# The last product of a two-block transformer, w_down_2, as seven block products in place of eight

**Profiler page.** How to read it: one execution, slowest core, us unless ns; L and a number is a source line. 1 busy time by engine, 2 the same in 40 slices (tenths; PEclk the granted TensorE clock), 3 DMA queues, 4 the chain that set the end, 5 groups by cost and what they waited for, 6 DMA issues and landing times.

```text
span 1583.9 us, 19578 instructions
## 1 busy us (share of the span) xinstructions
PE 1571.2 (99%) x7591; PEld 1297.3 (82%) x7591; DVE 773.7 (49%) x1111; ACT 503.1 (32%) x750; POOL 709.4 (45%) x273
## 2 busy tenths in 40 slices
PE   9999999999999999999999999999999999999998
PEld 6887788888888988888888887886788988888886
DVE  5901589910165566666103489987673331023203
ACT  3012211210024443443224335237643432124312
POOL 5875189678771344545433002421142244344451
PEclk9999999999999999999999999999999999999999
DMA  6242032232324233332233131331134122223221
GB/s 226 80 133 80 1 111 82 80 122 91 106 98 116 80 107 93 92 106 88 98 106 115 56 106 57 103 80 28 28 107 133 54 91 95 106 83 104 106 89 71
DMA packets 123286, 147.00 MB, mean 93 GB/s; under 512 B 5144, under 2 KB 98376, under 8 KB 123209
## 3 DMA queue, kind: packets, MB, share of 16 engines
q1 hardware_dynamic: 121334, 141.05, 27.8%
q10 hardware_dynamic: 1874, 4.85, 1.0%
HBM read 143.79 MB, written 2.10 MB: 92 GB/s over the span
## 4 chain that ended last, share of the span: by engine, by line
PE 94%; POOL 2%; issue 1%; ACT 1%; DVE 1%; DMA 1%; DVEq 0%; SPq 0%; POOLq 0%; ACTq 0%
PE ps L669 29%; PE ps L670 29%; PE ps L671 29%; PE ps L824 3%; PE ps L899 2%; PE ps L1066 1%; POOL w_lo L622 1%; PE ps L887 1%; PE ps L1083 1%; POOL w_hi L617 1%; PE ps L958 1%; PE ps L920 0%; DMA raw<-in_w_up 0%; POOL spare_lo_out L622 0%; ACT probs_b L1420 0%
## 5 line engine op out<-in xcount | busy, mean ns | idle before, releaser
L622 POOL TENSOR_TENSOR w_lo<-raw,w_hi 128x1024 fp32r<-128x1024 f32 x224 | 558.3, 2513 | 707.6 <-ACT w_hi L1131 704.8
L669 PE MATMUL ps<-hT_hi,w_hi 128*128 128x512 f32 (+1 forms) x928 | 356.2, 384 | 0.8 <-POOL w_lo L622 0.5
L670 PE MATMUL ps<-hT_lo,w_hi 128*128 128x512 f32 (+1 forms) x928 | 354.8, 382 | 0.0
L671 PE MATMUL ps<-hT_hi,w_lo 128*128 128x512 f32 (+1 forms) x928 | 354.8, 382 | 0.0
L1131 ACT ACTIVATE w_hi<-raw 128x2048 fp32r<-128x2048 f32 (+1 forms) x87 | 165.0, 1896 | 241.3 <-PE ps L669 210.8
L669 PEld LDWEIGHTS ps<-hT_hi,w_hi 128*128 128x128 f32 x928 | 174.7, 188 | 37.2 <-issue 2.3
L671 PEld LDWEIGHTS ps<-hT_hi,w_lo 128*128 128x128 f32 x928 | 174.7, 188 | 33.9
L670 PEld LDWEIGHTS ps<-hT_lo,w_hi 128*128 128x128 f32 x928 | 174.8, 188 | 33.3
L617 POOL TENSOR_TENSOR w_hi<-raw,cells 128x2048 fp32r<-128x2048 f32 x35 | 129.6, 3703 | 126.3 <-PE ps L669 125.2
L671 PE MATMUL ps<-w_hi,f_lo 128*128 128x512 f32 x400 | 155.6, 389 | 0.0
L669 PE MATMUL ps<-w_hi,f_hi 128*128 128x512 f32 x400 | 155.6, 389 | 0.0
(11 more groups left out here) (316 smaller groups left out, 2185.7 us busy)
## 6 DMA issues: line engine op xcount, KB each, us to landing
raw<-in_w_in SPq DMA_DIRECT2D x86, 512.0 KB, 4.6
raw<-in_w_up SPq DMA_DIRECT2D x76, 512.0 KB, 4.6
raw<-in_w_down SPq DMA_DIRECT2D x54, 512.0 KB, 4.2
raw<-in_w_out SPq DMA_DIRECT2D x16, 512.0 KB, 4.3
raw<-in_w_ret_o SPq DMA_DIRECT2D x8, 512.0 KB, 4.1
raw<-in_w_sgu_o SPq DMA_DIRECT2D x8, 512.0 KB, 4.0
x<-in_x SPq DMA_DIRECT2D x4, 512.0 KB, 6.1
raw<-in_w_branch_b SPq DMA_DIRECT2D x4, 512.0 KB, 6.0
```

The lines of the kernel that those rows point to most:

```text
L622: nc.gpsimd.tensor_tensor(lo[:, c], raw[:, s, c], hi[:, c].bitcast(f32), ALU.subtract).then_inc(unit_split, 1)
L669: first = nc.tensor.matmul(dst, a_hi, b_hi, start=start, stop=False)
L670: nc.tensor.matmul(dst, a_hi, b_lo, start=False, stop=False)
L671: return first, nc.tensor.matmul(dst, a_lo, b_hi, start=False, stop=stop)
```

**Starting point.**

| | before |
|---|---|
| median of 3 runs | 1584.16 us (1584.10 to 1584.23) |
| span of the profiled execution | 1583.9 us |
| TensorE matmul busy | 1571.2 us (99%) |
| VectorE busy | 773.7 us (49%) |
| ScalarE busy | 503.1 us (32%) |
| GpSimd busy | 709.4 us (45%) |
| DMA | 147.00 MB, mean 93 GB/s |

**Computes.**

```python
h2 = rmsnorm(x, mlp_norm_w[l])
u = jax.nn.relu(jnp.einsum('bld,df->blf', h2, w_up[l]))
x = x + jnp.einsum('blf,fd->bld', u * u, w_down[l])
...
return rmsnorm(x, final_norm_w)
```

**Patch.** The hidden units are taken in four groups of 1024, and the product of each group with its 1024 rows of w_down_2 is cut into blocks: tokens in two halves, rows in two halves, columns in two halves. Seven products of sums of blocks (24 matmuls each) give what eight gave. The names are those of the code: A11, A12, A21, A22 are the blocks of the hidden units, B11, B12, B21, B22 those of the weights; S1 to S4 and T1 to T4 are their sums and differences, all made by VectorE in float32 before the split. Products share PSUM banks ("chains"), and after each product the banks are added to x. The order is A11 B11, A12 B21, S1 T1, S2 T2, S3 T3, S4 B22, A22 T4. GpSimd makes the low part of all weights but those of S1 T1, which VectorE makes. There are now five raw buffers and three slots for split weights, each a whole unit or block of 128 x 2048, and every low part of a block of tokens is made once for each product. The units of w_up_2 are worked two groups ahead of the groups of w_down_2; at the end two groups of seven products follow each other. The final norm is written out for the new order of the last products. The core of the diff:

```diff
+PRODUCTS = ("A11 B11", "A12 B21", "S1 T1", "S2 T2", "S3 T3", "S4 B22", "A22 T4")
+LOADS = ("B11", "B21", "B12", "B22")
+CHAIN = {0: "a", 1: "b", 2: "c", 3: "a", 4: "a", 5: "c", 6: "a"}
+OPENS = (0, 1, 2)
+TO_X = ((0, 0), (0, 0), (2, 1), (0, 1), (2, 1), (0, 1), (2, 0))
+VECTOR_LOW = 2
+def second_mlp():
+    up = [[("up", q, j) for j in range(4)] for q in range(FF2_Q)]
+    down = [[("down", q, n) for n in range(7)] for q in range(FF2_Q)]
+    out = up[0][2:] + up[1]
+    for q in range(2, FF2_Q):
+        out += down[q - 2] + up[q]
+    return out + down[FF2_Q - 2] + down[FF2_Q - 1]
...
+RAW_SLOTS, W_SLOTS, A_SLOTS = 5, 3, 3
...
+HELD = {"B11": "B11", "B21": "B21", "B12": "B12", "B22": "B22", "T1": "B11", "T2": "B11", "T3": "B12", "T4": "B21"}
+ADDS = ("T1", "T2", "T3", "T4")
+TOKEN_SUMS = ("S3", "S1", "S2", "S4")
...
+def tail_banks():
+    out = []
+    for kind, q, j in STREAM:
+        for k in range(2):
+            if kind == "up":
+                out.append(2 + (2 * j + k) % 4)
+            else:
+                out.append({"a": 6 * (q % 2), "b": 2, "c": 4}[CHAIN[j]] + k)
+    return out
...
-            split_all(U0["up2_0"] + 2, JOINT["down2_1"])
-            for u in range(JOINT["down2_1"], N_UNITS):
-                split(u)
+            for v in range(len(STREAM)):
+                if low_count(v)[0]:
+                    continue
+                hi, lo = tail_slot(v)
+                pool.wait_ge(tail_hi, v + 1)
+                nc.gpsimd.tensor_tensor(lo[:, 0:UNIT // 2], tail_raw_of(v)[:, 0:UNIT // 2],
+                                        hi[:, 0:UNIT // 2].bitcast(f32), ALU.subtract)
+                nc.gpsimd.tensor_tensor(lo[:, UNIT // 2:UNIT], tail_raw_of(v)[:, UNIT // 2:UNIT],
+                                        hi[:, UNIT // 2:UNIT].bitcast(f32), ALU.subtract).then_inc(tail_low[0], 1)
...
+            def claim_tail(e):
+                b = TAIL_BANK[e]
+                if b in TAIL_BANK[:e]:
+                    pe.wait_ge(tail_taken, max(n for n in range(e) if TAIL_BANK[n] == b) + 1)
+                else:
+                    pe.wait_ge(evacuated[b], BANK.count(b))
+                return ps[:, b, :]
...
+            def down2_product(v, q, n):
+                hi, lo = [w.rearrange("p (k n) -> p k n", k=4) for w in tail_slot(v)]
+                s = (7 * q + n) % A_SLOTS
+                await_low(pe, v)
+                pe.wait_ge(a_lo_made, 7 * q + n + 1)
+                for t in range(2):
+                    dst = claim_tail(2 * v + t)
+                    tok = slice(t * P, (t + 1) * P)
+                    for kk in range(4):
+                        first, last = three(dst, a_hi[:, s, kk, tok], a_lo[:, s, kk, tok], hi[:, kk, :], lo[:, kk, :],
+                                            n in OPENS and kk == 0, kk == 3, n not in OPENS)
+                        if t == 0 and kk == 0:
+                            first.then_inc(tail_started, 1)
+                    last.then_inc(tail_ready, 1)
...
+            def tail_high(v):
+                kind, q, j = STREAM[v]
+                if kind == "up":
+                    await_loaded(act, kind, q, j)
+                else:
+                    w = PRODUCTS[j].split()[1]
+                    if w[0] == "B":
+                        await_loaded(act, kind, q, w)
+                    else:
+                        act.wait_ge(weights_added, 4 * q + ADDS.index(w) + 1)
+                if v < 2:
+                    act.wait_ge(unit_started, U0["up2"] + 1)
+                else:
+                    act.wait_ge(tail_started, v - 1)
+                nc.scalar.activation(tail_slot(v)[0], tail_raw_of(v), ACT.Copy).then_inc(tail_hi, 1)
+            def token_high(v):
+                kind, q, n = STREAM[v]
+                a_n = 7 * q + n
+                name = PRODUCTS[n].split()[0]
+                if name[0] == "A":
+                    act.wait_ge(squared, 8 * q + 8)
+                else:
+                    act.wait_ge(tokens_added, 4 * q + TOKEN_SUMS.index(name) + 1)
+                if a_n >= A_SLOTS:
+                    before = START[(a_n - A_SLOTS) // 7] + (a_n - A_SLOTS) % 7
+                    act.wait_ge(tail_started, before + 2)
+                else:
+                    act.wait_ge(tail_started, 1)
+                nc.scalar.activation(a_hi[:, a_n % A_SLOTS, :, :], tokens_of(q, name), ACT.Copy).then_inc(a_hi_made, 1)
...
+            N = len(STREAM)
+            for at_v in range(N):
+                if at_v:
+                    square(at_v - 1, 1)
+                if at_v + 2 < N:
+                    tail_high(at_v + 2)
+                    if STREAM[at_v + 2][0] == "down":
+                        token_high(at_v + 2)
+                square(at_v, 0)
...
+            def take(v, k):
+                kind, q, j = STREAM[v]
+                e = 2 * v + k
+                if kind == "up":
+                    c = 2 * j + k
+                    if q >= 2 and c == 0:
+                        dve.wait_ge(a_lo_made, 7 * (q - 1))
+                    dve.wait_ge(tail_ready, e + 1)
+                    V.tensor_scalar(f2[q % 2][:, c, :], ps[:, TAIL_BANK[e], :], 0.0, None,
+                                    ALU.max).then_inc(tail_taken, 1)
+                else:
+                    first, half = TO_X[j]
+                    row = x[:, first + k, half * S:half * S + S]
+                    dve.wait_ge(tail_taken, e)
+                    dve.wait_ge(tail_ready, e + 1)
+                    V.tensor_tensor(row, ps[:, TAIL_BANK[e], :], row, ALU.add).then_inc(tail_taken, 1)
+            def raw_part(q, name):
+                return tail_raw[PLACE["down", q, HELD[name]]]
+            def weight_sum(q, name):
+                out = raw_part(q, name)
+                if name == "T1":
+                    await_loaded(dve, "down", q, "B11")
+                    await_loaded(dve, "down", q, "B12")
+                    await_low(dve, START[q])
+                    made = V.tensor_tensor(out, raw_part(q, "B12"), out, ALU.subtract)
+                elif name == "T2":
+                    await_loaded(dve, "down", q, "B22")
+                    await_low(dve, START[q] + 2)
+                    made = V.tensor_tensor(out, raw_part(q, "B22"), out, ALU.subtract)
+                elif name == "T3":
+                    await_loaded(dve, "down", q, "B22")
+                    dve.wait_ge(weights_added, 4 * q + 1)
+                    made = V.tensor_tensor(out, raw_part(q, "B22"), out, ALU.subtract)
+                else:
+                    await_low(dve, START[q] + 1)
+                    dve.wait_ge(weights_added, 4 * q + 2)
+                    made = V.tensor_tensor(out, out, raw_part(q, "T2"), ALU.subtract)
+                made.then_inc(weights_added, 1)
+            def token_sum(q, name):
+                out = tokens_of(q, name)
+                if name == "S3":
+                    dve.wait_ge(squared, 8 * q + 8)
+                    if q:
+                        dve.wait_ge(a_lo_made, 7 * (q - 1) + 6)
+                    made = V.tensor_tensor(out, tokens_of(q, "A11"), tokens_of(q, "A21"), ALU.subtract)
+                elif name == "S1":
+                    dve.wait_ge(tokens_added, 4 * q + 1)
+                    made = V.tensor_tensor(out, out, tokens_of(q, "A22"), ALU.add)
+                elif name == "S2":
+                    dve.wait_ge(tokens_added, 4 * q + 2)
+                    dve.wait_ge(a_lo_made, 7 * q + 1)
+                    made = V.tensor_tensor(out, tokens_of(q, "S1"), out, ALU.subtract)
+                else:
+                    dve.wait_ge(tokens_added, 4 * q + 3)
+                    dve.wait_ge(a_lo_made, 7 * q + 2)
+                    made = V.tensor_tensor(out, out, tokens_of(q, "S2"), ALU.subtract)
+                made.then_inc(tokens_added, 1)
+            def token_low(v):
+                kind, q, n = STREAM[v]
+                a_n = 7 * q + n
+                dve.wait_ge(a_hi_made, a_n + 1)
+                V.tensor_tensor(a_lo[:, a_n % A_SLOTS, :, :], tokens_of(q, PRODUCTS[n].split()[0]),
+                                a_hi[:, a_n % A_SLOTS, :, :].bitcast(f32), ALU.subtract).then_inc(a_lo_made, 1)
+            def weight_low(v):
+                hi, lo = tail_slot(v)
+                dve.wait_ge(tail_hi, v + 1)
+                V.tensor_tensor(lo, tail_raw_of(v), hi.bitcast(f32), ALU.subtract).then_inc(tail_low[1], 1)
+            N = len(STREAM)
+            for at_v in range(N - 1):
+                if at_v:
+                    take(at_v - 1, 1)
+                kind, q, n = STREAM[at_v]
+                coming = next((c for c in range(FF2_Q) if START[c] - at_v in (1, 2)), None)
+                if kind == "down" and n == 0:
+                    token_sum(q, "S2")
+                elif kind == "down" and n == 1:
+                    token_sum(q, "S4")
+                if kind == "down" and 1 <= n <= 3:
+                    weight_sum(q, ADDS[n])
+                if coming is not None:
```

(168 more changed lines are left out.)

101 lines of the change are left out of this document (62 added, 39 removed).

**Effect.** Change in run time: +3.4%.

The changed kernel took 1638.18 us (median of 4 runs, 1635.95 to 1639.21) against 1584.13 us (1584.01 to 1584.23) for the kernel before: a ratio of 1.034, 95% interval 1.0325 to 1.0354, 54 us slower. The profiled execution of after, the fastest of the four, spans 1634.2 us, that of before 1583.9 us.

A forecast was written before the change was run, and what follows sets the result against it. The prediction took TensorE to set the pace before, and VectorE with GpSimd, counted as one resource, to delay products after. 1584 - 22 saved + 59 lost = 1621 us, shaded to 1616 us, range 1594 to 1640.

The forecast's parts named there:

- Gain of 21.8 us on TensorE: In the last product, seven block products for every eight take away 96 of 768 matmuls at 0.227 us each: 21.8 us.
- VectorE and GpSimd as one resource: In the groups of seven products, VectorE's passes do not run beside GpSimd, so both engines' times are added.
- the count of 46 us of shared work in 38.1 us: Per group of seven: 6 x 4.76 us of GpSimd and 17.7 us of VectorE, 46 us, to serve in 38.1 us.
- The fourth product 3 to 5 us late: In each group, S2 T2 starts 3 to 5 us late: sum 2.3, copy 1.90, low part 4.76, behind older VectorE work.
- The fifth product another 5 to 9 us late: In each group, S3 T3 starts another 5 to 9 us late; its bank is freed behind T4's sum.
- The sixth a little late: In each group, the sixth product starts a little late, within 13 us lost a group; no size of its own.
- 59 us of added time forecast: Over the four groups: 39 us lost in three and some 20 in the last, added to the kernel's time.
- a shading: On the whole time: the summed 1621 us was lowered to 1616 us, as passes may overlap better.
- Groups of 13 us: Each of three groups of seven products loses 13 us through late fourth, fifth and sixth products, 39 us together.
- the last, put at 20 us: The last group, with no up units ahead of it to prepare in, loses some 20 us.
- The way to the other side: VectorE's passes fall in GpSimd's gaps, stalls are 3 us a group, time 1575 us; faster by over 0.2% had 0.09.

**Why the prediction was right on the side and 22 us short.**

The prediction: 1616 us, range 1594 to 1640, slower with a chance of 0.88. Measured: 1638.18 us.

**The main cause.** The seven products give back more than they save because their operands and PSUM banks are not ready in time. In each group the fourth product starts 4.4 us late or more, because its weights pass through a sum on VectorE, a copy on ScalarE and a low part on GpSimd, one after the other; this leaves TensorE idle for 19.8 us in all. The fifth product uses the fourth's PSUM banks, and VectorE adds the fourth to x only behind the sum T4 and a low part of tokens; this leaves it idle for 32.0 us. With only that addition moved ahead of the two, the kernel took 1621.02 us against 1638.18 us, 17 us less. With the fifth and sixth product exchanged, so that the fifth uses other banks and weights that need no sum, it took 1608.25 us, 30 us less. With the four sums of weights left out it took 1596.83 us, 41 us less. With GpSimd's low parts for these products left out it took 1606.18 us, 32 us less. That last run takes away two things, GpSimd's own time in the fourth product's path and its hold on VectorE, and does not part them: in the first group the fourth product started 5.80 us after the third and not 10.04 us, and the fifth 12.98 us after the fourth and not 16.0 us. With the exchange and without GpSimd's low parts the kernel took 1566.57 us, 72 us less, and 0.8 us of waiting was left. No kernel that does all the work came below the one before: the best, with the exchange alone, is 24 us above it.

**The range held narrowly.** 1638.18 us lies 1.8 us inside its upper end. The mechanisms named were there, but the forecast owes its place in the range to the range's width and not to the sum, as the items below show.

**Gain of 21.8 us on TensorE: right.** 96 matmuls of 0.227 us are gone. With the fifth and sixth product exchanged and GpSimd's low parts left out, the kernel ran 17.6 us below the one before. Of the 4 us missing, 2 are in the groups (38.5 to 38.8 us each and not 38.1); the rest was not broken down.

**VectorE and GpSimd as one resource: right as a mechanism, not as a bound.** A 128x1024 low part took 1.22 us alone and 2.58 or 3.36 us beside GpSimd; GpSimd's halves went from 2.40 to as much as 4.4 us behind a sum of VectorE. The Trainium skill, in "SBUF — State Buffer", section "Who interferes with whom", says that a VectorE instruction with two SBUF inputs contends with a GpSimd instruction that reads SBUF, and calls the port pair that they share an exclusive lock. The trace agrees: the passes of 128x1024 that began under a GpSimd instruction ended about 1.1 us after it did. But the count of 46 us of shared work in 38.1 us explained only 8 us a group, against 16.6 us and more measured, and would have been the same in any order, while the exchange of two products took 30 us off.

**The fourth product 3 to 5 us late: right.** It waited 4.44 us in the first three groups (6.57 us in the last). Its path is serial, as the prediction had it: sum, copy, low part. Without the four sums it waited 1.60 us in those groups, without GpSimd's low parts 0.20 us.

**The fifth product another 5 to 9 us late: the right reason, mis-sized.** It started 16.0 us after the fourth, 10.6 us more than a product lasts (2.7 us of these were the fourth product running longer, and TensorE's idle wait was 7.5 to 8.9 us). The prediction saw that the bank is freed behind the sum T4. It did not see that VectorE is late even without contention. It sits idle 2.93 us before each of two low parts of tokens, because ScalarE makes a token block's high part only after the weight's, which waits for VectorE's sum. With GpSimd's low parts left out one such idle time was 2.92 us still, and the fifth product waited 7.26 us.

**The sixth a little late: so it came out, but for a reason that the prediction did not have.** The sixth and seventh products waited for nothing. The sixth started 1.4 us late because the fifth ran longer, and for that, the clock, the prediction had no term: here luck helped. Behind each idle stretch of 4.4 us or more the granted clock was 0.50 of full, the lower of the two levels (1.2 and 2.4 GHz), and 7 to 14 matmuls started 0.427 us apart; then the clock was 1.00 and they started 0.227 us apart again. The fourth product took 8.16 and the fifth 6.86 us in the first group, instead of 5.44. This came to 16.9 us over the four groups. The 2.7 us at the fourth product set nothing: the chain that ended last runs over VectorE and ScalarE from 1321.89 to 1352.58 us, and the fifth product started 16.0 us after the fourth in all four groups, while the fourth itself took from 7.11 to 8.53 us. The 1.4 to 2.0 us at the fifth was paid in full. The Trainium skill, "TensorE: Matmul & The Clock Gate", section "Part 1: The HAM clock gate", gives 426.7 ns between starts of 512-column matmuls at 1.2 GHz; the trace agrees (0.426 and 0.427 us).

**Sum: 59 us of added time forecast, 71.3 us measured, and a shading that was wrong.** Groups of 13 us measured 16.6 to 17.2 us (in the first, 4.6 us at the fourth product, 10.6 at the fifth, 1.4 at the sixth for the fifth's half clock); the last, put at 20 us, measured 20.5 us. The prediction then took its own sum from 1621 to 1616 us because passes might overlap better. They overlapped no better. The way to the other side, VectorE's passes in GpSimd's gaps and stalls of 3 us a group, did not come about in any kernel that does all the work.

**What to carry to other kernels.**

When a change trades matmuls for sums on another engine, write that engine's list in its order, with the waits for its partners, and find which entry frees the buffer that the next product needs. Its place in the list was worth 17 us here with nothing else changed, and a next product with other banks and no weight sum 30 us. Total busy time is a poor guide: VectorE was busy 35 of 55 us in a group and still set the start of the fifth product. Passes of GpSimd and passes of VectorE with two inputs in SBUF should be added, not overlapped: those that met here ended one after the other.

**What the runs showed of the hardware that was not expected.**

- VectorE and GpSimd alternate, one instruction each, when both have work waiting: in the changed kernel GpSimd's half at 1346.36 took 4.38 us (2.40 us alone), about 2.2 us of it behind T4, and VectorE's low part begun at 1348.47 ended 1.1 us after it. The recorded length of a GpSimd instruction thus holds VectorE's turn, and that of a VectorE instruction GpSimd's.
- A pass of 8 columns on VectorE waited as a whole one does: 1.00 us for 128x8 with GpSimd busy, against 0.16 us in the same run at 1325.44 with GpSimd idle. Making these passes short did not spare them the wait.
- Around waits of 4.43 to 4.46 us the next 7 to 14 matmuls ran at half clock; around waits of 3.86 us half clock began some matmuls after the wait had ended (24 matmuls 0.302 us apart on the mean). Behind waits of 1.30 to 1.98 us there was none (0.232 to 0.233 us). Waits of 2.14 and 2.15 us in the kernel with the addition moved ahead went both ways: in three groups, 7.9 us behind the start of a product that had itself waited 1.6 to 1.8 us, half clock followed (0.301 us); in one, where that wait had been 1.30 us, it did not (0.232 us).
